# Two transformer blocks on one core: scale, guard and value products of the first attention

**Profiler page.** How to read it: one execution, slowest core, us unless ns; L and a number is a source line. 1 busy time by engine, 2 the same in 40 slices (tenths; PEclk the granted TensorE clock), 3 DMA queues, 4 the chain that set the end, 5 groups by cost and what they waited for, 6 DMA issues and landing times.

```text
span 974.2 us, 15265 instructions
## 1 busy us (share of the span) xinstructions
PE 937.4 (96%) x6103; PEld 704.4 (72%) x6103; DVE 477.6 (49%) x856; ACT 405.5 (42%) x658; POOL 431.9 (44%) x281
## 2 busy tenths in 40 slices
PE   8999999999999999888898999999999999999997
PEld 4887688877888444443443799777678799999996
DVE  3375175556157632222221713544455288777775
ACT  3453365455333421211111544456874454443442
POOL 3675767455874156252420599755666400000000
PEclk9999999999999999999999999999999999999999
DMA  9998954432898899999999888533344556453611
GB/s 370 413 394 325 375 192 143 126 108 87 305 364 343 347 416 416 408 413 410 414 410 385 318 334 259 156 109 96 122 123 133 202 229 244 163 224 134 252 45 43
DMA packets 51133, 252.09 MB, mean 259 GB/s; under 512 B 10753, under 2 KB 11393, under 8 KB 34561
## 3 DMA queue, kind: packets, MB, share of 16 engines
q1 hardware_dynamic: 44592, 248.10, 67.3%
q0 software_dynamic: 6480, 3.17, 1.2%
HBM read 294.22 MB, written 1.05 MB: 303 GB/s over the span
## 4 chain that ended last, share of the span: by engine, by line
PE 82%; DMA 9%; DVE 4%; ACT 3%; issue 2%; SPq 0%; POOL 0%; DVEq 0%; POOLq 0%; ACTq 0%
PE ps L1055 34%; PE ps L1434 18%; DMA big<-in_pieces_dram 6%; PE ps L1566 4%; PE ps L897 2%; PE ps L1595 2%; PE ps L1907 2%; PE ps L1644 2%; PE ps L1176 2%; PE ps L1659 2%; DMA cst<-in_pieces_dram 2%; DMA big<-in_mod_dram 2%; PE ps L1523 1%; PE ps L1080 1%; PE ps L1581 1%
## 5 line engine op out<-in xcount | busy, mean ns | idle before, releaser
L2581 POOL TENSOR_TENSOR wl<-ring,wh 128x1024 fp32r<-128x1024 f32 (+5 forms) x140 | 308.8, 2227 | 125.7 <-ACT wh L2016 119.9
L2016 ACT ACTIVATE wh<-ring 128x1024 fp32r<-128x1024 f32 (+5 forms) x144 | 139.2, 981 | 120.7 <-PE ps L1055 82.9
L1055 PE MATMUL ps<-wh,hTh 128*128 128x512 f32 (+3 forms) x380 | 150.9, 397 | 1.1 <-ACT dring L2136 0.7
L1055 PE MATMUL ps<-wl,hTh 128*128 128x512 f32 (+3 forms) x380 | 145.9, 384 | 0.0
L1055 PE MATMUL ps<-wh,hTl 128*128 128x512 f32 (+3 forms) x348 | 133.5, 384 | 0.0
L1434 PE MATMUL ps<-hTs,wsp 128*128 128x256 f32 x1056 | 128.8, 283 | 0.5 <-DVE wsp L3362 0.5
L1434 PEld LDWEIGHTS ps<-hTs,wsp 128*128 128x128 f32 x1056 | 128.1, 192 | 1.6 <-DVE wsp L3362 0.8
L2573 POOL TENSOR_TENSOR small<-small 128x2 f32<-128x2 f32 (+2 forms) x7 | 5.3, 761 | 259.6 <-DVE small L3691 192.7
L1055 PEld LDWEIGHTS ps<-wh,hTh 128*128 128x128 f32 x380 | 71.4, 188 | 25.2 <-issue 10.6
L1055 PEld LDWEIGHTS ps<-wl,hTh 128*128 128x128 f32 x380 | 71.6, 188 | 12.5
L1055 PEld LDWEIGHTS ps<-wh,hTl 128*128 128x128 f32 x348 | 65.4, 188 | 12.9
(11 more groups left out here) (562 smaller groups left out, 1755.3 us busy)
## 6 DMA issues: line engine op xcount, KB each, us to landing
big<-in_pieces_dram SPq DMA_DIRECT2D x34, 2048.0 KB, 19.9
ring<-in_wa_dram SPq DMA_DIRECT2D x64, 512.0 KB, 4.3
big<-in_mod_dram SPq DMA_DIRECT2D x11, 2048.0 KB, 11.5
ring<-in_ffn_dram SPq DMA_DIRECT2D x11, 2048.0 KB, 9.1
ring<-in_wb_dram SPq DMA_DIRECT2D x42, 512.0 KB, 3.8
dring<-in_ffn_dram SPq DMA_DIRECT2D x11, 1024.0 KB, 5.0
tenth<-in_pieces_dram SPq DMA_DIRECT2D x8, 1024.0 KB, 15.9
ring<-in_wb_dram SPq DMA_DIRECT2D x12, 384.0 KB, 5.4
```

Source lines behind the costliest of these rows:

```text
L1055: mm = pe.matmul(out, x[i], y[j], start=(p, c, k) == (0, 0, 0), stop=(c, k) == (KD - 1, 2), skip_group_check=True)
L2016: nc.scalar.activation(quarter(name, q, "high"), quarter(name, q, "raw"), ACT.Copy).then_inc(s_qh, 1)
L2581: nc.gpsimd.tensor_tensor(quarter(name, q, "low"), quarter(name, q, "raw"), quarter(name, q, "high"), ALU.subtract).then_inc(s_ql, 1)
```

**Timings so far.**

| | before |
|---|---|
| time, median of 3 runs | 976.29 us (973.76 to 977.99) |
| profiled execution, its own time | 976.03 us |
| its span | 974.2 us |
| TensorE matmul (PE) busy | 937.4 us, 96% |
| TensorE weight load (PEld) busy | 704.4 us, 72% |
| VectorE (DVE) busy | 477.6 us, 49% |
| ScalarE (ACT) busy | 405.5 us, 42% |
| GpSimd (POOL) busy | 431.9 us, 44% |
| granted TensorE clock, mean | 0.992 |

**Reference program.**

```python
def chunk_causal_mla_attention(q_nope, q_rope, k_nope, k_rope, v):
    scale = (QK_NOPE + QK_ROPE) ** -0.5          # 128 + 64
    ...
        s = (jnp.einsum('bqhd,bkhd->bhqk', qn, k_nope)
             + jnp.einsum('bqhr,bkr->bhqk', qr, k_rope)).astype(jnp.float32) * scale
        q_chunk = (blk * Q_BLOCK + jnp.arange(Q_BLOCK)) // CHUNK
        mask = key_chunk[None, :] <= q_chunk[:, None]
        s = jnp.where(mask, s, -jnp.inf)
        p = jax.nn.softmax(s, axis=-1).astype(v.dtype)
        return jnp.einsum('bhqk,bkhd->bqhd', p, v)
```

**Modification.** The scale is multiplied in VectorE's masking operation, so that the maxima and the exponentials need no scaling afterwards. The guard against a zero sum, formerly a maximum with a constant, becomes a reduction over pairs of columns, of which the second holds the constant. The values are stored as a high and a low fp32r part; the turned probabilities are copied by ScalarE to a high fp32r part, and VectorE subtracts that from the PSUM copy to a low part. The value product of a head is then three pairs of fp32r matmuls in place of one pair of float32 matmuls. VectorE forms the low probabilities of head u-1 after the maxima of head u and waits there for ScalarE's copy.

```diff
+        vah = nc.alloc_sbuf_tensor_at("vah", [P, NT, D], F32R, offset=big_at + 4 * place["va"][0])
+        val = nc.alloc_sbuf_tensor_at("val", [P, NT, D], F32R, offset=tenth_at)
+        pTh = nc.alloc_sbuf_tensor_at("pTh", [P, 3, SPAN], F32R, offset=pT_at)
+        pTl = nc.alloc_sbuf_tensor_at("pTl", [P, 2, SPAN], F32R, offset=tenth_at + 4 * (NT * D + T))
...
 TensorE, attention
-                                pe.wait_ge(s_pTc, s - 1)
+                                pe.wait_ge(s_pTl, MH + s - 1)
...
-                            v0, v1 = value(kind, h)
-                            pe.matmul(dst[:, 0:T], v0, pT[:, s % 3, 0:T], start=first, stop=False,
-                                      skip_group_check=True)
-                            pe.matmul(dst[:, P:T], v1, pT[:, s % 3, T:SPAN], start=False, stop=last,
-                                      skip_group_check=True).then_inc(s_pv, 1)
+                            high, low = pTh[:, s % 3, :], pTl[:, s % 2, :]
+                            for n, (v, p) in enumerate(((0, high), (1, high), (0, low))):
+                                if n == 2:
+                                    pe.wait_ge(s_pTl, MH + s + 1)
+                                v0, v1 = value(v, h)
+                                pe.matmul(dst[:, 0:T], v0, p[:, 0:T], start=first and n == 0, stop=False,
+                                          skip_group_check=True)
+                                mm = pe.matmul(dst[:, P:T], v1, p[:, T:SPAN], start=False, stop=last and n == 2,
+                                               skip_group_check=True)
+                            mm.then_inc(s_pv, 1)
...
 ScalarE, attention
-                        nc.scalar.copy(pT[:, s % 3, :], ps[:, 3 + s % 2, 0:SPAN]).then_inc(s_pTc, 1)
+                        nc.scalar.activation(pTh[:, s % 3, :], ps[:, 3 + s % 2, 0:SPAN], ACT.Copy).then_inc(s_pTc, 1)
...
-            attention(UNITS1, 0, 0, 0, float((NOPE + ROPE) ** -0.5), lambda kind, h: (ya[:, h, :], 0, P),
+            attention(UNITS1, 0, 0, 0, 1.0, lambda kind, h: (ya[:, h, :], 0, P),
...
 VectorE, at the start, the values and attention
+            for i in range(2):
+                V.memset(small[:, 38 + 8 * i:40 + 8 * i], TINY).then_inc(c_dve, 1)
...
-                V.tensor_copy(va[:, i % 2, 512 * (i // 2):512 * (i // 2 + 1)], bank(f"va{i}")).then_inc(s_gv, 1)
+                cs = slice(512 * (i // 2), 512 * (i // 2 + 1))
+                link(V.tensor_copy(vah[:, i % 2, cs], bank(f"va{i}")))
+                V.tensor_tensor(val[:, i % 2, cs], bank(f"va{i}"), vah[:, i % 2, cs], ALU.subtract).then_inc(s_gv, 1)
...
-                        link(V.tensor_scalar(sm[:, 4:6], sm[:, 2:4], TINY, None, ALU.max))
+                        sums = sm.rearrange("p (a b) -> p b a", b=4)[:, 2:4, :]
+                        link(V.tensor_reduce(sm[:, 4:6], sums, AX.X, ALU.max))
...
-                            tile, slope = bias(kind, g, h)
-                            V.scalar_tensor_tensor(a[:, g, :], tile, slope, ps[:, s % 2, 0:SPAN], ALU.mult, ALU.add
+                            tile = bias(kind, g, h)
+                            V.scalar_tensor_tensor(a[:, g, :], ps[:, s % 2, 0:SPAN], scale, tile, ALU.mult, ALU.add
...
-                        if scale is None:
-                            V.tensor_reduce(sm[:, 1:2], a[:, :, P:SPAN], AX.XY, ALU.max, negate=True
-                                            ).then_inc(s_nm, 1)
-                        else:
-                            link(V.tensor_reduce(sm[:, 1:2], a[:, :, P:SPAN], AX.XY, ALU.max, negate=True))
-                            V.tensor_scalar(sm[:, 0:2], sm[:, 0:2], scale, None, ALU.mult).then_inc(s_nm, 1)
+                        V.tensor_reduce(sm[:, 1:2], a[:, :, P:SPAN], AX.XY, ALU.max, negate=True).then_inc(s_nm, 1)
+                    if u >= 1:
+                        for g in range(len(todo[u - 1][1])):
+                            s = at[u - 1] + g
+                            dve.wait_ge(s_pTc, s + 1)
+                            if s >= 2:
+                                dve.wait_ge(s_pv, s - 1)
+                            V.tensor_tensor(pTl[:, s % 2, :], ps[:, 3 + s % 2, 0:SPAN], pTh[:, s % 3, :], ALU.subtract
+                                            ).then_inc(s_pTl, 1)
```

More of the change, by code:

```diff
@@ L505, in build @@
         s_used, s_route, s_cum = sem("s_used"), sem("s_route"), sem("s_cum")
+        s_pTl = s_mst
         MASK, GSP, WHL, XIDX = 1, 2, 3, 4
@@ L1324, in _ @@
             attention(UNITS1, 0, 0, 0, scores1,
-                      lambda kind, h: (va[:, 0, h * VH:(h + 1) * VH], va[:, 1, h * VH:(h + 1) * VH]),
+                      lambda low, h: tuple((vah, val)[low][:, t, h * VH:(h + 1) * VH] for t in range(NT)),
                       lambda kind, h: (0, P), lambda kind: (True, True), gates_beside)
@@ L2703, in _ @@
             V = nc.vector
+            for i in range(2):
+                V.memset(small[:, 38 + 8 * i:40 + 8 * i], TINY).then_inc(c_dve, 1)
+            link.n += 2
             V.memset(small[:, 496:500], -0.5).then_inc(c_dve, 1)
@@ L3070, in low_beside @@
                                     ALU.subtract).then_inc(s_ql, 1)
-            attention(UNITS1, 0, 0, float((NOPE + ROPE) ** -0.5), lambda kind, g, h: (const("chunk"), 1.0), low_beside)
+            attention(UNITS1, 0, 0, float((NOPE + ROPE) ** -0.5), lambda kind, g, h: const("chunk"), low_beside)
             def pairs_low(n, hi, lo, half):
```

**Forecast.** TensorE was taken to bound the attention stage usually, other matmuls filling nearly every round. From 976.3 us, less 1.5 for waits, plus 0 for products, 2.5 for late rounds and 0.8 for value splits: 978.1; predicted 978.0, range 974.0 to 982.0.

**After the run.** The edit hardly moved the run time (+0.28%).

The changed kernel takes 978.27 us (median; 976.28 to 980.99) against 976.12 us in the same sessions: ratio 1.0028, 95% interval 1.0019 to 1.0037, so 1.9 to 3.6 us slower. The profiled execution took 976.81 us, its span was 975.0 us. Single executions of one kernel spread by 4 to 5 us, so the traces are read for a stretch around the attention, and the times for the sum.

What follows compares the result with a forecast made beforehand.

Steps and rivals of the forecast that it cites:

- The sum: Whole kernel: 976.3 - 1.5 + 0 + 2.5 + 0.8 = 978.1 us; within 0.5% given 0.78, slower by more 0.16.
- The removed scaling returns about 1.5 us of TensorE's waits for the copies: Attention rounds: a softmax chain without the scaling gives back about 1.5 of 1.7 us of TensorE's waits for probability copies.
- Three one-pass pairs cost what one four-pass pair cost: Value products per head: three pairs take about 0.66 us, the four-pass pair 0.65, so nothing is added.
- feared slow rate of narrow one-pass products: Value products: one-pass products of 128 columns might take 0.22 us each, adding 2.9 us, for 981 us.
- Splitting the values costs 0.8 us ahead of the mLSTM part: Ahead of the mLSTM part: a subtraction per value tile makes TensorE wait about 0.8 us for the last, an estimate.
- The late rounds lose 2.5 us: Last two rounds: low probabilities lengthen VectorE's queue by up to 1.9 us each; 2.5 us taken for both.
- The cap: Attention rounds: TensorE's 1.7 us of waits for probability copies, in three rounds, limits what a shorter softmax chain returns.
- carried the difference to the end unchanged: After the attention: later stages stay bound by the same matmuls and transfers, so the difference persists to the end.

**Why the prediction was right, and where its terms were off.**

**The main cause.** The kernel became 2.7 us slower (ratio 1.0028) because VectorE's new subtraction for the low probabilities waits for a copy that ScalarE makes only after two exponentials, and in the last two rounds weight splits and the next normalisation are queued behind that wait. TensorE then stood idle 2.9 us until it could turn the last two heads' probabilities, where it had 0.6 before, and its granted clock fell in the same stretch. With only ScalarE's order turned, copy ahead of exponentials, and all work kept, the ratio to before was 0.9995 (0.9986 to 1.0005): the loss is gone, and the trace returns 3.39 us in the late rounds. In the kernel before, the same turn changed the late rounds by 0.03 us; its gain there, 1.7 us in time, lies by the trace in the middle rounds, where the change had already taken those waits away.

**The sum was right, and its closeness is in part luck.** Forecast: 978.0 us, no change beyond half a per cent, slower by 1.8 us by its sum. Measured: 978.27 us, slower by 2.7 us (1.9 to 3.6). Direction and place hold; the size was a little low, which the two times, 0.3 us apart, don't show. The terms can be checked in a stretch of one trace of each kernel, from the last filler matmul ahead of the mLSTM part to the first branch matmul behind the attention: 81.99 us before, 84.88 after. The cuts are at the first mLSTM scores and at the filler of round 4.

- *The removed scaling returns about 1.5 us of TensorE's waits for the copies.* The middle rounds became 1.54 us shorter, but not all of that is waiting. The forecast counted three waits, 1.7 us in all. Two lie in the middle rounds and went, 0.29 and 0.88 us; with each went 0.27 us by which the first product behind it had been longer in the chain (0.70 for 0.43). The third lies in the last round, and a wait of the same length is there after the change too:

```profile
199.93 0.70 PE L1301 MATMUL ps<-pT,big 128*128 128x256 f32 x2 [0.29 <-ACT pT L2178]
...
206.16 0.70 PE L1301 MATMUL ps<-pT,big 128*128 128x256 f32 x2 [0.88 <-ACT pT L2178]
...
235.27 0.70 PE L1301 MATMUL ps<-pT,big 128*128 128x256 f32 x2 [0.57 <-ACT pT L2178]
```

- *Three one-pass pairs cost what one four-pass pair cost.* Right: 0.64 against 0.65 us per head. The feared slow rate of narrow one-pass products isn't there: a product of 128 columns stands in the chain with about 0.06 us, one of 256 with 0.12 to 0.17.
- *Splitting the values costs 0.8 us ahead of the mLSTM part.* Measured 0.72 us; without the low part of the values it was 0.
- *The late rounds lose 2.5 us.* The mechanism was right and the size was low: 3.71 us. The longer waits before the last two turnings are 2.9 - 0.6 = 2.3 us of it. The rest was not in the sum: at a granted clock of 0.92 and 0.86 (means of two 8 us windows; the clock's two levels are 1.2 and 2.4 GHz) the 16 transposes behind the attention took 2.75 us for 1.94, and the last head's products 238.28 - 236.74 = 1.54 us, for 1.07 us when ScalarE's copy came first.

**One step was wrong in its reasoning.** The gain of the shorter softmax chain was capped at the 1.7 us that TensorE had waited for the copies. With the scale and the guard changed alone the kernel took 0.9968 of before (0.9953 to 0.9983), 3.1 us less, and the stretch shrank by 2.4 us. The cap counted one wait, that for the copy; TensorE also waited for normalised probabilities in the late rounds (0.6 us), and with the scale and the guard alone that wait is gone and the late part 0.7 us shorter. With the products changed alone the kernel took 1.0039 of before (1.0022 to 1.0057), 3.8 us more. So the 2.7 us hide two larger effects. The forecast had 1.5 us for the first, half of what it returned alone, and 3.3 for the second; that the sum came out so near owes something to these misses working against each other.

**The new form of the guard returns little.** Before, `tensor_scalar` instructions on 128x2 numbers took far more, in the mean, than the 0.17 us of those that nothing delayed (VectorE's groups in 182 to 238 us: busy us, mean ns, idle before; L3059 scales the maxima, L3030 is the guard, L3036 and L3037 normalise):

```profile
L3059 DVE TENSOR_SCALAR small<-small 128x2 f32<-128x2 f32 x8 | 6.4, 803 | 0.3
...
L3037 DVE TENSOR_SCALAR att<-att,small 128x256 f32<-128x256 f32 x8 | 3.8, 473 | 0.0
L3030 DVE TENSOR_SCALAR small<-small 128x2 f32<-128x2 f32 x8 | 3.6, 448 | 6.3 <-ACT att L2198 6.3
...
L3036 DVE TENSOR_SCALAR att<-att,small 128x128 f32<-128x128 f32 x8 | 2.3, 287 | 0.3
```

Beside one that took 1.21 us, from 209.74 to 210.95, GpSimd was busy with a weight split from 208.52 to 210.91. With the scale and the guard changed alone, the guard is a reduction and short, but the next `tensor_scalar` takes the delay over:

```profile
L3040 DVE TENSOR_SCALAR att<-att,small 128x128 f32<-128x128 f32 x8 | 5.1, 637 | 0.3
...
L3041 DVE TENSOR_SCALAR att<-att,small 128x256 f32<-128x256 f32 x8 | 2.9, 364 | 0.0
...
L3034 DVE TENSOR_REDUCE small<-small 128x2 f32<-128x4 f32 x8 | 1.2, 156 | 7.4 <-ACT att L2198 7.4
```

Guard and normalisation together took 448 + 287 + 473 = 1208 ns a head before and 156 + 637 + 364 = 1157 then, so 0.4 us of VectorE's time over eight heads, while the scaling of the maxima, now gone, took 6.4 us. That points to the scale as the source of the 3.1 us; the two weren't timed apart. The Trainium skill, SBUF — State Buffer, section Who interferes with whom, says that `tensor_scalar` can take the port pair that VectorE shares with GpSimd, when its operands allow it, that whichever of the two engines issues first keeps the pair for its whole instruction while the other blocks, and that `tensor_reduce` on this chip never contends. The trace agrees: 1.21 us for the `tensor_scalar` beside a split that had begun before it, and a mean of 156 ns for the reductions.

**What stays open.** With the weight splits put ahead of the subtraction the ratio was 1.0003, although the one profiled execution shows the stretch only 0.8 us shorter; that execution was the longest of twelve, and what the others gained, and where, isn't shown. Behind the attention single executions differ: in the one traced of before, six filler matmuls behind the mixer's output took 4.65 us at a granted clock of 0.72 (316 to 322 us), after the change 3.02 at 1.00 (318 to 324 us), so a difference of 2.7 us at the branch matmuls was 0.8 at the first expert. The forecast carried the difference to the end unchanged; the times over many executions bear that out (2.7 us), the two traced ones alone don't (976.81 against 976.03 us).

**What to carry to other kernels.**

When a product is split into high and low parts, look for where the low part's input comes from: an engine that works in order and waits in the middle of its queue delays all that stands behind. Put the producer of that input ahead of work that isn't needed sooner (here the copy ahead of the exponentials), and look at rounds in which the waiting engine has extra work, not at the average round. If two halves of a change can be built apart, time them apart: a small sum hid a gain of 3 us and a loss that cost more.

**What the runs showed of the hardware that was not expected.**

- With less work for TensorE its late rounds took longer, in the one execution traced: without the low part of the values and its product pair, the part from the filler of round 4 to the branch matmuls took 35.65 us, against 34.58 with them. TensorE waited 3.5 us instead of 2.9 for the last two turnings, 0.5 of the difference for a VectorE instruction that took 0.87 us instead of 0.34 beside a split on GpSimd, and the 16 transposes behind took 3.43 us, against 2.75 and, at the full clock, 1.94.
- No single gap was long where the clock fell: with the change as it stands TensorE stood idle 1.59, 1.26 and 0.58 us between 228.8 and 236.7 us, with matmuls between, and the granted clock was 0.92 and then 0.86. With ScalarE's copy first it stood idle 0.96 and 0.58 us, and the clock stayed at 1.00.
- Putting a reduction in the place of a `tensor_scalar` beside a busy GpSimd shortened that instruction from 448 to 156 ns and lengthened the next `tensor_scalar` from 287 to 637 ns.
